# A mixture of experts' last tile put to its tokens by products with ones and zeros, the other rows gathered once the tile ahead of it is stored

### What is the reference?

```python
def moe(h, router_w, router_b, w_gate_up, w_down):
    ...
    gid = jnp.argmax(group_score, axis=-1)
    in_group = (jnp.arange(N_EXPERTS) // EXPERTS_PER_GROUP)[None, :] == gid[:, None]
    _, idx = lax.top_k(jnp.where(in_group, sel, MASK_VALUE), TOP_K)
    w = jnp.take_along_axis(scores, idx, axis=-1)
    w = w / jnp.sum(w, axis=-1, keepdims=True)
    combine = jnp.sum(jax.nn.one_hot(idx, N_EXPERTS, dtype=jnp.float32) * w[..., None], axis=1)
    gu = jnp.einsum('nd,edf->nef', hf, w_gate_up)
    g, u = jnp.split(gu, 2, axis=-1)
    act = jax.nn.silu(g) * u * combine[..., None].astype(h.dtype)
    return jnp.einsum('nef,efd->nd', act, w_down).reshape(B, T, D)

def trunk_layer(...):
    ...
    x = x + g2 * moe(h, router_w, router_b, w_gate_up, w_down)
```

### What does the change do?

The last tile's rows are no longer stored and gathered. VectorE builds, for each token tile, a 128x128 matrix of ones and zeros (`last_rows`: slot's token equal to the column's token), TensorE multiplies it with the last tile's `ys`, and VectorE adds the product from PSUM to x. Gather indices that fall into the last tile (or behind it) are redirected to one row of zeros at the end of `y_rows`. The gathers wait only for the stores up to the tile ahead of the last. Their ten buffers become a ring of seven that lies apart from the tiles' buffers, and each gathered row block is added to x by itself: three adds for a token tile instead of two. The loops on TensorE, ScalarE, VectorE and SyncE compare a register that was loaded once with the iteration's number, instead of loading `tile_used` in each iteration. `added_at(n)` is the count of `s_cm` at which gather n's rows are added.

```diff
--- before.py
+++ after.py
...
@@ -223,18 +224,20 @@
         tt[0] = e0
         hg = carve2(2 * D).rearrange("p (s n) -> p s n", s=2)
         hgT = carve2(2 * D).rearrange("p (s k n) -> p s k n", s=2, k=KC)
+        sg, ha, haT = (carve2(2 * DE).rearrange("p (s n) -> p s n", s=2) for _ in range(3))
         ys = carve2(2 * D).rearrange("p (s n) -> p s n", s=2)
         g2sel = carve2(D)
-        sg, ha, haT = (carve2(2 * DE).rearrange("p (s n) -> p s n", s=2) for _ in range(3))
+        NRING = 7
+        pair_rows = carve2(NRING * D).rearrange("p (r n) -> p r n", r=NRING)
         assert tt[0] <= T_SIZE
-        tt[0] = e0
-        yab = carve2(2 * NT * D).rearrange("p (t c n) -> p t c n", t=NT, c=2)
-        xn_next = carve2(NT * D).rearrange("p (t n) -> p t n", t=NT)
-        fg = carve2(D)
-        assert tt[0] <= T_SIZE
+        xn_next = T[:, e0:e0 + NT * D].rearrange("p (t n) -> p t n", t=NT)
+        assert NT * D <= 4 * D + 6 * DE
+        last_rows = g2b.rearrange("p s n -> p (s n)")[:, 0:TOK]
+        fg = hflat[:, 0:D]
+        BANK_LAST = [6, 4, 2, 4, 4]
         gate_dram = nc.dram_tensor("gate_lines", (8, D), F32, kind="Internal").ap()
         h_dram = nc.dram_tensor("h_rows", (TOK, D), F32, kind="Internal").ap()
-        y_dram = nc.dram_tensor("y_rows", (NS * P, D), F32, kind="Internal").ap()
+        y_dram = nc.dram_tensor("y_rows", (NS * P + 1, D), F32, kind="Internal").ap()
 
         def chain(eng, s, start=0):
 
@@ -965,7 +968,9 @@
 
                     spare = NS - 2 * NT
                     if layer == 0:
-                        sp.dma_start(y_dram[2 * NT * P:, :].rearrange("(n p) c -> p n c", p=P),
+                        sp.dma_start(y_dram[NS * P, :].rearrange("(a b) -> a b", b=P), winmask[0:KC, P:2 * P])\
+                          .then_inc(s_fill, 16)
+                        sp.dma_start(y_dram[2 * NT * P:NS * P, :].rearrange("(n p) c -> p n c", p=P),
                                      cst[:, 0:D].unsqueeze(1).to_broadcast([P, spare, D])).then_inc(s_fill, 16)
                     sp.wait_ge(s_free, side_at["state", 1] + 1)
                     for d in range(2):
...
@@ -1799,7 +1808,13 @@
                                            AX.X, ALU.add))
                     link(dve.tensor_scalar(looped_f, looped_f, 2.0, None, ALU.mult))
                     dve.tensor_copy(tiles_looped, looped_f)
-                    dve.tensor_copy(slot_i, slot_f)
+                    limit_f = rt[:, 1582:1583]
+                    redirect = rt[:, 3250:3250 + 2 * NT]
+                    link(dve.tensor_scalar(limit_f, looped_f, float(P), 2.0 * P, ALU.mult, ALU.add))
+                    link(dve.tensor_scalar(redirect, flat, limit_f, float((NS + 1) * P), ALU.is_ge, ALU.mult))
+                    link(dve.tensor_tensor(redirect, redirect, flat, ALU.add))
+                    dve.tensor_scalar(slot_i.rearrange("p c t -> p (c t)"), redirect, float(NS * P), None, ALU.min)
+                    dve.tensor_copy(slot_token_f, PS[:, 5, 0:NS])
                     dve.tensor_scalar(of_ctx, PS[:, 5, 0:NS], float(P), None, ALU.is_lt)
                     dve.tensor_scalar(of_lat, PS[:, 5, 0:NS], float(P), None, ALU.is_ge)
                     dve.wait_ge(s_slw, 1)
@@ -1815,20 +1830,21 @@
             LAST = NS - 1
             assert NS % 2 == 1
 
-            def load_last(eng):
-
-                return eng.value_load(tiles_looped[0:1, 0:1], min_val=0, max_val=LAST - 2) + 2
+            def added_at(n):
+
+                return 3 * (n // 2) + n % 2 + 1
 
             def over_tiles(eng, step, first):
 
 
                 for j in range(first, 3):
                     step(j, j % 2, j)
+                looped = eng.value_load(tiles_looped[0:1, 0:1], min_val=0, max_val=LAST - 2)
                 with eng.Fori(0, (LAST - 2) // 2) as it:
-                    used = eng.value_load(tile_used[0:1, bass.ds(it * 2 + 3, 1)], min_val=0, max_val=1)
-                    with eng.If(used > 0):
+                    with eng.If(looped > it * 2):
                         step(it * 2 + 3, 1, 3)
                         step(it * 2 + 4, 0, 3)
+                return looped + 2
 
             with nc.Block() as block:
                 @block.sync
@@ -1842,8 +1858,7 @@
                     load_gate_up(sp, 1, 1, 1)
                     load_down(sp, 1, 1, 1)
                     load_gate_up(sp, 2, 0, 2)
-                    over_tiles(sp, step, 3)
-                    load_down(sp, load_last(sp), 0, 2)
+                    load_down(sp, over_tiles(sp, step, 3), 0, 2)
                     if layer + 1 < DEPTH:
                         load_cache_k(sp, layer + 1)
                     else:
@@ -1873,9 +1888,12 @@
                     pool.wait_ge(s_all, 2)
                     for t in range(NT):
                         for cc in range(2):
-                            pool.indirect_dma_start(out=yab[:, t, cc, :], out_offset=None, in_=y_dram,
+                            n = 2 * t + cc
+                            if n >= NRING:
+                                pool.wait_ge(s_cm, added_at(n - NRING))
+                            pool.indirect_dma_start(out=pair_rows[:, n % NRING, :], out_offset=None, in_=y_dram,
                                                     in_offset=bass.IndirectOffsetOnAxis(slot_i[:, cc, t:t + 1], 0))\
-                                .then_inc(s_cg[t], 16)
+                                .then_inc((s_cy if cc else s_cg)[t], 16)
                     for t in range(NT):
                         pool.wait_ge(s_ms, t + 1)
                         pool.tensor_tensor(rs[:, t:t + 1], ms[:, t:t + 1], minus_half[:, 0:1], ALU.pow).then_inc(s_pw, 1)
@@ -1939,15 +1957,31 @@
                         ins.then_inc(s_via, 1)
 
                     rows(0, 0, 0)
-                    over_tiles(pe, step, 0)
-                    last = load_last(pe)
+                    last = over_tiles(pe, step, 0)
                     turn(last, 0, 2)
                     down(last, 0, 2)
+
+                    def add_last(t):
+                        if t == 0:
+                            pe.wait_ge(s_eye, last + 1)
+                            pe.wait_ge(s_lr, NT)
+                            pe.wait_ge(s_exe, last + 2)
+                        if t >= 3:
+                            pe.wait_ge(s_cm, 3 * (1 if t == 3 else 3) + 3)
+                        for b in range(2):
+                            ins = pe.matmul(PS[:, BANK_LAST[t] + b, :], last_rows[:, col(t)], ys[:, 0, half(b)],
+                                            start=True, stop=True)
+                        ins.then_inc(s_lp, 1)
+
+                    for t in range(4):
+                        add_last(t)
+                    if layer + 1 == DEPTH:
+                        add_last(4)
                     if layer + 1 < DEPTH:
                         for t in range(NT):
                             pe.wait_ge(s_xn, t + 1)
-                            if t == 0:
-                                pe.wait_ge(s_eye, last + 1)
+                            if t == 1:
+                                pe.wait_ge(s_cm, 3 * 2 + 3)
                             if t >= 2:
                                 pe.wait_ge(s_eva, t - 1)
                                 pe.wait_ge(s_ev, t - 1)
@@ -1985,20 +2021,18 @@
                         if least >= 2:
                             store(j - 2, par)
                     rows_evac(0, 0, 0)
-                    over_tiles(act, step, 0)
-                    last = load_last(act)
+                    last = over_tiles(act, step, 0)
+                    store(last - 1, 1)
                     act.wait_ge(s_etr, last + 1)
                     act.activation(haT[:, 0, :], PS[:, 4, 0:DE], ACT.Copy).then_inc(s_etc, 1)
-                    store(last - 1, 1)
-                    store(last, 0)
-                    act.wait_ge(s_eys[0], last * 8 + 16)
+                    act.wait_ge(s_eys[0], last * 8)
                     act.activation(small[:, 0:1], minus_half[:, 0:1], ACT.Copy).then_inc(s_all, 1)
                     act.wait_ge(s_eys[1], last * 8)
                     act.activation(small[:, 1:2], minus_half[:, 0:1], ACT.Copy).then_inc(s_all, 1)
                     for i in range(NT + 3):
                         if 1 <= i <= NT:
                             t = i - 1
-                            act.wait_ge(s_cm, 2 * t + 2)
+                            act.wait_ge(s_cm, 3 * t + 3)
                             act.activation(xn_next[:, t, :], x[:, t, :], ACT.Square, scale=1.0 / 32,
                                            accum_out=ss[:, t:t + 1]).then_inc(s_sq, 1)
                         if layer + 1 < DEPTH and 2 <= i <= NT + 1:
@@ -2045,20 +2079,29 @@
                         if least >= 1:
                             select_g2(j - 1, least - 1)
                             out(j - 1, 1 - par, least - 1)
-                    over_tiles(dve, step, 0)
-                    last = load_last(dve)
```

(28 more changed lines are left out.)

### What does the profiler show before the change?

One profiled execution on the slowest core, in us unless ns is written; L12 is line 12 of the kernel. 1 busy time (PEld: TensorE's weight loads), 2 busy tenths in 40 slices (PEclk: granted clock), 3 DMA queues, 4 the chain that ended last, 5 costly groups with the idle time before them and its releaser, 6 DMA issues. The chain is left out here.

```text
span 1478.1 us, 18958 instructions
## 1 busy us (share of the span) xinstructions
PE 1291.6 (87%) x6682; PEld 776.6 (53%) x6683; DVE 634.0 (43%) x1312; ACT 347.9 (24%) x807; POOL 220.2 (15%) x197
## 2 busy tenths in 40 slices
PE   2999997799999889999759999779998967999980
PEld 1557754477744354454345675446775434444440
DVE  0111653677643523333351156267764342333335
ACT  3211002355521211111141100235552210111111
POOL 0000122521000011011030012164101001111004
PEclk9899999999999889999979999999999976999995
DMA  9610003546362589999445000354503214999945
GB/s 341 256 30 4 0 4 123 175 163 196 138 250 89 224 289 341 376 368 363 187 142 174 4 1 4 114 175 150 141 2 134 87 59 180 324 372 359 374 165 227
DMA packets 114570, 262.66 MB, mean 178 GB/s; under 512 B 10280, under 2 KB 19008, under 8 KB 114496
## 3 DMA queue, kind: packets, MB, share of 16 engines
q1 hardware_dynamic: 100816, 211.85, 40.6%
q0 software_dynamic: 8064, 29.36, 5.3%
q10 hardware_dynamic: 5616, 20.45, 3.4%
HBM read 230.38 MB, written 34.41 MB: 179 GB/s over the span
## 5 line engine op out<-in xcount | busy, mean ns | idle before, releaser
L1901 PE MATMUL PS<-W,T 128*128 128x512 f32 x544 | 243.2, 601 | 4.5 <-ACT T L1967 4.5
L1901 PEld LDWEIGHTS PS<-W,T 128*128 128x128 f32 x544 | 104.6, 193 | 136.2 <-issue 130.4
L673 PE MATMUL PS<-W,hT 128*128 128x384 f32 x320 | 129.8, 487 | 0.0
L1919 PE MATMUL PS<-W,T 128*128 128x512 f32 x272 | 125.9, 607 | 1.4 <-ACT T L1991 1.4
L2038 DVE TENSOR_TENSOR T<-PS,T 128x256 f32<-128x256 f32 x34 | 14.4, 425 | 217.7 <-ACT T L1978 217.7
L1533 PE MATMUL PS<-W 128*128 128x512 f32 x240 | 106.5, 593 | 0.0
L638 PE MATMUL PS<-hT,W 128*128 128x512 f32 x192 | 99.5, 600 | 0.0
L1461 POOL DMA_INDIRECT T<-h_rows,T x36 | 42.1, 1171 | 368.2 <-PE PS L1891 315.5
L1978 ACT ACTIVATE T<-PS 128x256 f32<-128x256 f32 x34 | 13.0, 383 | 312.1 <-PE PS L1901 312.1
L676 PEld LDWEIGHTS PS<-W,hT 128*128 128x128 f32 x320 | 60.8, 190 | 42.3
L1919 PEld LDWEIGHTS PS<-W,T 128*128 128x128 f32 x272 | 50.1, 194 | 52.8 <-issue 52.8
(11 more groups left out here) (290 smaller groups left out, 1985.3 us busy)
## 6 DMA issues: line engine op xcount, KB each, us to landing
W<-in_w_gate_up SPq DMA_DIRECT2D x34, 2048.0 KB, 12.5
W<-in_mod_w SPq DMA_DIRECT2D x19, 2048.0 KB, 8.0
W<-in_w_down SPq DMA_DIRECT2D x34, 1024.0 KB, 10.5
y_rows<-T ACTq DMA_DIRECT2D x34, 512.0 KB, 8.6
W<-in_w_in SPq DMA_DIRECT2D x8, 2048.0 KB, 14.9
T<-gate_lines SPq DMA_DIRECT2D x16, 512.0 KB, 7.7
y_rows<-cst SPq DMA_DIRECT2D x1, 7680.0 KB, 33.6
T<-in_mod_w SPq DMA_DIRECT2D x3, 2048.0 KB, 14.7
```

The lines of the kernel that those rows point to most:

```text
L673: pe.matmul(out[:, 0:QW].rearrange("p (j v d) -> p j v d", v=KVH, j=G), lhsT, w[:, 0:QW].rearrange("p (v j d) -> p j v d", v=KVH, j=G), st ...
L1901: last = pe.matmul(PS[:, 2 + par, :], hgT[:, par, k, :], w[:, k, :], start=(k == 0), stop=(k == KC - 1))
L1919: last = pe.matmul(PS[:, 6 + b, :], haT[:, par, col(f)], w[:, f, col(b, 512)], start=(f == 0), stop=(f == 1))
```

### How long did it take before?

| | us |
|---|---|
| median of 3 runs | 1482.43 (1478.38 to 1482.99) |
| profiled execution, its own time | 1479.93 |
| its span | 1478.1 |
| TensorE matmul busy | 1291.6 (87%) |
| VectorE busy | 634.0 (43%) |
| ScalarE busy | 347.9 (24%) |
| GpSimd busy | 220.2 (15%) |
| expert matmuls L1901, L1919 | 243.2 and 125.9 |

### What was predicted before the run?

The prediction took TensorE to pace the expert loop and the change to act on each layer's end chain: 2.7 us off the first layer plus 4 off the last, 6.7 off 1482.4, giving 1475.7 us, range 1471 to 1480.

### Faster or slower?

About level: a run takes 0.43% less time than it did.

| | before | with the change |
|---|---|---|
| median of 5 runs, us | 1479.77 (1478.38 to 1482.99) | 1475.79 (1474.39 to 1477.22) |
| ratio to before, 95% interval | | 0.9957 (0.9937 to 0.9977) |
| span of the profiled execution, us | 1478.1 | 1474.5 |

What follows compares the result with a forecast made beforehand.

Steps and rivals of the forecast that it cites:

- The first gather, 9.5 us earlier: End of each layer: first gather waits only for the store of the tile ahead, starting near 1439 instead of 1448.62.
- The condition named with it: Loop's end: skipped iterations no longer load from memory, so ScalarE can issue the store of the tile ahead near 1435.9.
- Three adds where there were two, the combine is VectorE's: Combine: each token tile needs three adds of 1.23 us instead of two, all on VectorE, which then sets its pace.
- Last layer, 4 us gained: Last layer's end: 9 us earlier start, minus 5 us for four later tiles' third adds and a little waiting.
- First layer, 2.7 us gained: First layer's end: third adds and a wait of about 4 us leave tile 1's values matmul about 2.7 us earlier.
- TensorE's own pace carries that to the end: First layer's end: the 2.7 us gained at the start of tile 1's values matmul stays through to the end.
- Inside the expert loop, no change: Expert loop: TensorE sets the pace and the change barely touches it.
- The other side: Both layers' ends: slow skipped iterations and store, 5 us lost in the first, 2 gained in the last: 1485.5 us; slower 0.05.
- the rival: The forecast's strongest way to a slower kernel, 1485.5 us, with skipped iterations still slow and the store landing slowly; slower 0.05.

### Why was the prediction right in its time and wrong in its parts?

**The main cause of the measured outcome** is the loop that compares a register, the larger of two gains that overlap. With that part alone on the kernel before, the median was 1471.88 us against 1479.72, 7.8 us faster; the whole change, timed beside it, had 1476.43 us. The way out of the loop lay on the path: behind the last computed tiles TensorE, ScalarE and VectorE each walked through four skipped iterations with a load in each, which left 3.16 us without work on TensorE and 5.0 to 5.8 on VectorE ahead of the last tile's down product, its scaling and its store. In the traces the register takes 8.1 us off the two layers' ends (from the last tile's sigmoid to the next layer's first product, and to the end of the kernel).

On top of the register the new way of the last tile's rows loses. With the gathers held back to the last store, the two ends took 113.69 us against 100.05 with the register alone: 13.6 us of cost. Its parts were not taken apart in that kernel, but the largest must be the third adds (ten of 1.22 us). About 2 us, by the rows of the two traces, is the last tile's down product, which starts 1.1 us later in each layer because ScalarE's copy ahead of it stands behind a store that waits for VectorE. The early gathers give 11.0 us back. That leaves 2.6 us lost, and 8.1 less 2.6 is the 5.5 us that the whole change gains in these stretches.

Without the register the same new way gains: with everything changed but the loop's loads kept, the median was 1478.10 us against 1481.74, 3.6 us faster, and the two ends took 1.6 us less than before. So the gains do not add up, and what the register is worth depends on what stands beside it: 8.1 us alone, and as the last part 3.9 us in the traces, of which the timed runs show nothing (ratios to before of 0.9965 without it, 0.9957 and 0.9967 with it). Both parts work on the same wait, that of the first gather for the last tile's way through the loop's end to memory: each alone moved it (4.2 and 9.2 us), and together it moved 9.8. In the traces the register is the larger part in either order, and alone it is the larger by the medians too.

**The time.** The prediction said 1475.7 us, 6.7 us faster, and the kernel took 1475.79. Part of the closeness is chance: the gain was 4.0 us between the medians, and 3.4 to 9.3 us by the interval of the ratio (0.9937 to 0.9977), and the median of the kernel before, measured again, was 2.7 us lower than the one that the prediction started from.

**The first gather, 9.5 us earlier.** Measured 9.8 in both layers, and the cause named, a wait only for the store of the tile ahead, is the right one: with the loads kept in the loop and all else changed, the gather still came 9.2 us earlier. The condition named with it, skipped iterations without loads that let this store out in time, was worth only 0.6. The step that failed is the price of these iterations: the 5.03 us gap on VectorE entered as something that holds the early store, and not as a stretch of the path of the kernel before. With the register alone, waits on stores unchanged, the first gather came 4.2 us earlier and the kernel was 7.8 us faster, so nearly half of the shift, and more than the whole gain, was to be had without the new way of the last rows.

**Three adds where there were two, the combine is VectorE's.** Right. With the third adds cut to 8 columns the kernel took 1464.08 us, and the last layer's end 4.7 us less. The Trainium skill, in "VectorE: DVE Perf Modes", section "The TRN2 errata", gives a Vector add of two fp32 tensors (N + 151) / 0.96 ns; at 1024 columns the estimate by it is 1.224 us, and this case's traces agree with 1.22 to 1.23 us.

**Last layer, 4 us gained.** Measured 4.66 from the last tile's sigmoid to the end. One term was too large and helped: the prediction gave the first add 6.9 us behind the first gather, as before, but the add now waits for one gather where it waited for two, and came 4.9 us behind it (1439.87 to 1444.75), in the first layer 5.1.

**First layer, 2.7 us gained.** Measured 0.84. The order was read rightly: the prediction had token tile 4's third add wait for a product that TensorE issues behind the values of tile 0, about 4 us, and it waited 4.77. It had the values of tile 1 start 2.7 us earlier, and counted from the sigmoid they started 2.59 us earlier. That this fits is in part luck. The prediction left 5.3 of 9 us at hT of tile 0, which takes off three of the four third adds ahead of it (four would leave 4.1), and 6.9 were left; from there to the values of tile 1 it took off 2.6 us, and 4.35 went. The failed term is that "TensorE's own pace carries that to the end": these values took 5.38 us instead of 3.62, with a granted clock of 0.67 in the mean instead of 1.00, behind 1.90 us in which TensorE stood idle for the late add. With that one product issued ahead of the values the idle time vanished, both values products took 3.62 us, and the first layer's end came 5.2 us earlier (median 1472.40 us). The Trainium skill, "TensorE: Matmul & The Clock Gate", section "What's actually happening", has the clock at one of two rates, 1.2 or 2.4 GHz, by how busy the array has recently been; the traces agree (the products of one token tile with the last rows took 3.78 us at a granted clock of 0.50 and 1.88 at 1.00).

**Inside the expert loop, no change.** Right: 11.40 and 11.39 us for a tile.

**The other side.** The prediction's strongest way to a slower kernel had the early start give less than the adds and the order in TensorE's queue cost. With the register in place the balance of these two is in fact negative, 11.0 us against 13.6. With the skipped iterations as slow as before, one of the rival's conditions, the first layer's end lost 1.9 us and the last layer's gained 3.5: the signs are those of the rival (5 lost, 2 gained), the sizes are not, and the kernel was 3.6 us faster than before.

### What carries over to other kernels?

When a change has two parts, price each on the kernel as it was, not only as a help to the other: the register alone gained 7.8 us, the rest alone 3.6, and both together 4.0 and 3.3 in two measurements, since they shorten the same wait. An idle stretch marked as issue time behind a loop can be the cheaper of the two to take away. A loop over the most tiles there can be pays for its unused iterations at its end, where the last tile waits on every engine; keep a load out of them. And an added wait on TensorE is to be priced with its clock: behind the 1.90 us gap the next product took 1.76 us more.

### What did the runs show of the hardware?

- A skipped iteration with a register load from memory is dear. On the kernel before, with four skipped iterations, taking the loads out (and the one behind the loop to its front) shortened VectorE's gap from 5.03 to 1.27 us in the last layer and from 5.77 to 1.97 in the first, which is an estimate of 0.75 to 0.95 us for each load (four or five of them); TensorE's 3.16 us gap disappeared. In the iterations that ran, the loads cost nothing that the cadence shows (11.40 and 11.39 us for a tile).
- TensorE's down product of the last tile took 5.37 us behind 3.16 us and 0.68 us idle, and 3.67 us behind 1.45 us idle. The length of the gap does not decide it alone: behind the 2.6 us that it waited in the change (twice), with tile 4's product first, with the third adds narrow and with the gathers held back, two layers each, it took 3.67 us seven times and 5.09 to 5.22 us three times. The values product took 5.38 us behind 1.94 us idle in four traces (the change twice, the loads put back, the gathers held back), and 3.62 to 3.69 us in the two where it followed with at most 0.9 us between.
- The ring of seven buffers and the redirected rows left no mark: most gathers still started 1.24 us apart, as before, and the last layer's combine waited for them only at the first token tile, 1.65 and 1.22 us.
